# First norm of a diffusion transformer layer: order of weight loads, of the first product rounds, and who scales the rows

## The edit

Shift weights are loaded first and stay in their four slots; all eight scale tiles get slots of their own and are loaded behind them. On VectorE the scale of latent row k and the low half of row k - 1 of chunk 0 alternate; the context scales follow. The rows are multiplied by the root on GpSimd, and gain and shift are applied by ScalarE, in one pass for the high half and one in place. TensorE takes the plain products of group 0 and then of group 1 with chunk 0, row by row, before the sums of chunks 1 and 2. The second group of `w1_raw` is loaded ahead of the other chunks. The splits of the eight plain weight pieces get buffers of their own (`plain_hi`, `plain_lo`) in place of the ring; a few addresses move.

```diff
         def ada_a_load(sp, k):
             if k >= 4:
-                sp.wait_ge(ada_mul, (k - 3) * 2)
-            sp.dma_start(ada_a_w[:, k % 4], w_ada[k]).then_inc(ada_a_in[k // 2 % 2], 16)
+                sp.wait_ge(shift_mm, DK)
+            sp.dma_start(ada_a_w[:, k], w_ada[k]).then_inc(ada_a_in[k // 2], 16)
...
         def ada_load(sp, n):
             if n == 0:
                 sp.wait_ge(b_lo_s, B_LOWS)
+                sp.wait_ge(p_mm, 2 * PLAIN)
...
         def shift_vector(dve):
             dve.wait_ge(shift_mm, DK + 1)
             dve.tensor_tensor(mods[:, 0], bank[:, 1, 0:2 * DK].rearrange("p (k c) -> p k c", c=2), bada_sb[:, 0],
-                              ALU.add).then_inc(gains_done, 1)
-            dve.wait_ge(gains_done, 2)
+                              ALU.add).then_inc(gains_done, 2)
+            link(dve, "dve", dve.scalar_tensor_tensor(out=gain_pre[:, 0], in0=bada_sb[:, 1], scalar=1.0,
+                                                      in1=pre_sb[:, 0], op0=ALU.add, op1=ALU.mult))
 
         def modulation(dve, out, w, by, junk):
             dve.tensor_tensor_reduce(out=junk, in0=w, in1=by, scale=1.0, scalar=0.0, op0=ALU.mult, op1=ALU.add,
                                      accum_out=out).then_inc(ada_mul, 1)
 
-        def ada_a_tile(dve, k):
+        def ada_a_tile(dve, k, c):
+            n = DK * c + k
             if k == 0:
-                dve.wait_ge(cond_silu, 5)
-            dve.wait_ge(ada_a_in[k // 2 % 2], 32 * (k // 4 + 1))
-            for c in range(2):
-                if 2 * k + c >= 2:
-                    dve.wait_ge(ada_mul, 2 * k + c - 1)
-                modulation(dve, mods[:, 1, k, c:c + 1], ada_a_w[:, k % 4], cond_all[c][:, :], ada_a_junk[:, c])
+                dve.wait_ge(cond_silu, 3 + 2 * c)
+            dve.wait_ge(ada_a_in[k // 2], 32)
+            if n:
+                dve.wait_ge(ada_mul, n)
+            modulation(dve, mods[:, 1, k, c:c + 1], ada_a_w[:, k], cond_all[c][:, :], ada_a_junk[:, :])
+
+        def latent_scale(dve, k):
+            dve.wait_ge(ada_mul, k + 1)
+            dve.scalar_tensor_tensor(out=gain_pre[:, 0, k, 0:1], in0=mods[:, 1, k, 0:1], scalar=pre_sb[:, 0, k, 0:1],
+                                     in1=gain_pre[:, 0, k, 0:1], op0=ALU.mult, op1=ALU.add).then_inc(scale_s, 1)
+
+        def context_scale(dve):
+            dve.wait_ge(ada_mul, 2 * DK)
+            link(dve, "dve", dve.tensor_tensor(mods[:, 1, :, 1], mods[:, 1, :, 1], pre_sb[:, 0, :, 1], ALU.mult))
+            dve.tensor_tensor(gain_pre[:, 0, :, 1], gain_pre[:, 0, :, 1], mods[:, 1, :, 1], ALU.add).then_inc(scale_s, 1)
...
+            if q == 2 and k == 0:
+                pe.wait_ge(n1_root, 2)
...
-        def n1_scale(dve, q, k):
+        def n1_scale(pool, q, k):
             if k == 0:
-                dve.wait_ge(n1_root, q + 1)
-            c, x = int(q == 1), n1_x(q, k)
-            dve.scalar_tensor_tensor(out=x, in0=x, scalar=gain_pre[:, 0, k, c:c + 1], in1=n1_rstd(q), op0=ALU.mult,
-                                     op1=ALU.mult).then_inc(n1_scaled, 1)
+                pool.wait_ge(n1_root, q + 1)
+            x = n1_x(q, k)
+            pool.tensor_tensor(x, x, n1_rstd(q), ALU.mult).then_inc(n1_scaled, 1)
 
         def n1_high(act, q, k):
             act.wait_ge(n1_scaled, DK * q + k + 1)
-            c = int(q == 1)
-            act.activation(n1_split(q, k)[0], n1_x(q, k), ACT.Identity, bias=mods[:, 0, k, c:c + 1]).then_inc(b_hi_s, 1)
+            act.wait_ge(scale_s, k + 1 if q == 0 else DK + 1)
+            act.wait_ge(gains_done, 2)
+            c, x = int(q == 1), n1_x(q, k)
+            by, shift = gain_pre[:, 0, k, c:c + 1], mods[:, 0, k, c:c + 1]
+            act.activation(n1_split(q, k)[0], x, ACT.Identity, bias=shift, scale=by)
+            act.activation(x, x, ACT.Identity, bias=shift, scale=by).then_inc(b_hi_s, 1)
 
         def n1_low(dve, q, k):
             dve.wait_ge(b_hi_s, DK * q + k + 1)
-            c = int(q == 1)
             hi, lo = n1_split(q, k)
-            dve.scalar_tensor_tensor(out=lo, in0=n1_x(q, k), scalar=mods[:, 0, k, c:c + 1], in1=hi.bitcast(F32),
-                                     op0=ALU.add, op1=ALU.subtract).then_inc(b_lo_s, 1)
-
-        def n1_shift(act, q, k):
-
-            act.wait_ge(b_lo_s, DK * q + k + 1)
-            if q == 2 and k < 4:
-                act.wait_ge(t_s, 1)
-            x = n1_x(q, k)
-            act.activation(x, x, ACT.Identity, bias=mods[:, 0, k, 0:1]).then_inc(n1_shifted, 1)
+            dve.tensor_tensor(lo, n1_x(q, k), hi.bitcast(F32), ALU.subtract).then_inc(b_lo_s, 1)
...
-            if n == 1:
-                sp.wait_ge(n1_stat, DK * 3)
...
-        PLAIN_BANK = ((0, 2, 3, 4), (0, 2, 1, 5))
-
-        def plain_block(pe, n, tile, h, beside=lambda k: None):
+            return (plain_hi[g], plain_lo[g]) if g < 8 else (s_hi[g % RING], s_lo[g % RING])
+
+        PLAIN_BANK = ((0, 2, 3, 4), (1, 5, 0, 2))
+
+        def plain_step(pe, n, tile, h, k):
 
             acc = bank[:, PLAIN_BANK[n][tile + 2 * h]]
-            if n and h == 0:
+            if n and h and k == 0:
                 pe.wait_ge(silu_s, tile + 1)
-            for k in range(DK):
-                if k % 4 == 0:
-                    pe.wait_ge(s_lo_s, entry(n, 2 * tile + k // 4) + 1)
-                if n == 0:
-                    pe.wait_ge(b_lo_s, 2 * DK * h + k + 1)
-                w_hi, w_lo = s_of(n, 2 * tile + k // 4)
-                last = split3(pe, acc, (w_hi[:, k % 4], w_lo[:, k % 4]), n1_split(2 * h, k), k == 0, k == DK - 1)
-                beside(k)
-            last.then_inc(p_mm, 1)
+            if k % 4 == 0:
+                pe.wait_ge(s_lo_s, entry(n, 2 * tile + k // 4) + 1)
+            pe.wait_ge(b_lo_s, 2 * DK * h + k + 1)
+            w_hi, w_lo = s_of(n, 2 * tile + k // 4)
+            last = split3(pe, acc, (w_hi[:, k % 4], w_lo[:, k % 4]), n1_split(2 * h, k), k == 0, k == DK - 1)
+            if k == DK - 1:
+                last.then_inc(p_mm, 1)
...
-                    pe.wait_ge(uo_s, {0: 1, 1: 2, 2: 4, 5: 3}[i])
+                    pe.wait_ge(uo_s, {0: 2, 1: 1, 2: 3, 5: 4}[i])
...
         def first_tensor(pe):
-            def context_sums(k):
-                for i in range(2):
-                    if k < 4:
-                        n1_sum(pe, 1, 2 * k + i)
-
-            plain_block(pe, 0, 0, 0, beside=context_sums)
-            plain_block(pe, 0, 1, 0, beside=lambda k: n1_sum(pe, 2, k))
-            context_product(pe, 0, 0)
-            context_product(pe, 0, 1)
-            plain_block(pe, 0, 0, 1)
-            plain_block(pe, 0, 1, 1)
-            plain_block(pe, 1, 0, 1)
-            plain_block(pe, 1, 0, 0)
-            context_product(pe, 1, 0)
-            plain_block(pe, 1, 1, 1)
-            plain_block(pe, 1, 1, 0)
-            context_product(pe, 1, 1)
+            for n in range(2):
+                for k in range(DK):
+                    for tile in range(2):
+                        plain_step(pe, n, tile, 0, k)
+            for q in (1, 2):
+                for k in range(DK):
+                    n1_sum(pe, q, k)
+            for tile in range(2):
+                context_product(pe, 0, tile)
+            for k in range(DK):
+                for tile in range(2):
+                    plain_step(pe, 0, tile, 1, k)
+            for tile in range(2):
+                context_product(pe, 1, tile)
+            for tile in range(2):
+                for k in range(DK):
+                    plain_step(pe, 1, tile, 1, k)
...
-                act.wait_ge(p_mm, steps_before(n + 1) if n else 4)
+                act.wait_ge(p_mm, steps_before(n + 1) if n else 6)
...
             act.preload_act_table_set("silu_and_others")
-            s_high(act, 1, 0)
             silu_plain(0, 0, 1)
             silu_plain(1, 0, 2)
+            for q in (1, 2):
+                for k in range(DK):
+                    n1_high(act, q, k)
             silu_ctx(0)
-            for k in range(4, DK):
-                n1_shift(act, 2, k)
-            s_high(act, 1, 1)
             t_high(act, 3)
-            s_high(act, 1, 2)
-            silu_plain(0, 1, 5)
-            s_high(act, 1, 3)
-            for k in range(4):
-                n1_shift(act, 2, k)
-            silu_plain(1, 1, 6)
+            silu_plain(0, 1, 7)
+            silu_plain(1, 1, 8)
             t_high(act, 5)
-            for k in range(4, DK):
-                n1_shift(act, 0, k)
             s_high(act, 2, 0)
             t_high(act, 6)
             s_high(act, 2, 1)
...
-                dve.wait_ge(p_mm, steps_before(1) + (2, 1, 4, 5)[b])
+                dve.wait_ge(p_mm, (3, 11, 12, 4)[b])
...
             t_sum(dve, 3)
-            s_low(dve, 1, 0)
-            s_low(dve, 1, 1)
             t_low(dve, 3)
             t_sum(dve, 4)
-            s_low(dve, 1, 2)
-            s_low(dve, 1, 3)
             t_sum(dve, 5)
             for i in range(4):
                 s_sum(dve, 2, i)
```

(157 more changed lines are left out.)

## What the kernel has to compute

```python
D_MODEL, SEQ, CTX_LEN, D_FF = 1024, 1024, 256, 2816

def rmsnorm(x, g):
    xf = x.astype(jnp.float32)
    y = xf * lax.rsqrt(jnp.mean(xf * xf, axis=-1, keepdims=True) + EPS)
    return (y * g.astype(jnp.float32)).astype(x.dtype)

def modulate(h, shift, scale):
    return h * (1 + scale[:, None, :]) + shift[:, None, :]

def ffn_sublayer(x, g_pre, g_post, shift, scale, gate, w_in, w_out):
    h = modulate(rmsnorm(x, g_pre), shift, scale)
    a, b = jnp.split(h @ w_in, 2, axis=-1)
    y = (jax.nn.silu(a) * b) @ w_out
    return x + MACARON_WEIGHT * gate[:, None, :] * rmsnorm(y, g_post)

# m_lat: nine vectors of silu(c) @ w_ada + b_ada; m_ctx: the same of c_ctx
h_lat = ffn_sublayer(x, norm_pre[0], norm_post[0], m_lat[0], m_lat[1], m_lat[2], ffn1_w_in, ffn1_w_out)
h_ctx = ffn_sublayer(ctx, norm_pre[0], norm_post[0], m_ctx[0], m_ctx[1], m_ctx[2], ffn1_w_in, ffn1_w_out)
```

## The kernel as it stood

| what | us |
|---|---|
| time, median of 2 runs (1317.3 to 1317.66) | 1317.48 |
| profiled execution, its own time | 1312.53 |
| its span, slowest core (2) | 1310.7 |
| spans of all cores | 1301.3 to 1310.7 |
| TensorE busy (PE) | 1248.7, 95% |
| VectorE busy (DVE) | 918.8, 70% |
| ScalarE busy (ACT) | 545.1, 42% |
| GpSimd busy (POOL) | 249.9, 19% |

### Profiler output for the unedited kernel

The page is one execution under the profiler, slowest core; times in us unless marked ns, Lnnn a source line. Parts: engine busy times, 40 slices in busy tenths (PEclk is TensorE's granted clock), DMA queues, the critical chain, the costliest instruction groups (busy, mean ns, idle before and its releaser), DMA issues. The chain is left out here.

```text
span 1310.7 us, 17162 instructions; the slowest of 8 cores (1301.3 to 1310.7 us)
## 1 busy us (share of the span) xinstructions
PE 1248.7 (95%) x6326; PEld 1024.7 (78%) x6326; DVE 918.8 (70%) x1373; ACT 545.1 (42%) x854; POOL 249.9 (19%) x358
## 2 busy tenths in 40 slices
PE   7799799899999999999999999999989999997998
PEld 2378688788888888888888888889768887576886
DVE  2868587877888888788756565888773342556886
ACT  3464222223223223223355454375464334446775
POOL 0035333343343333343300020000002100000000
PEclk9899999899999999999999999999999999998999
DMA  9522765755756766666699775587421000175992
GB/s 285 175 89 97 233 219 159 259 161 200 236 202 212 227 206 217 209 216 210 226 278 290 234 240 166 159 254 244 161 81 49 1 17 1 24 266 200 333 341 105
DMA packets 94277, 245.04 MB, mean 187 GB/s; under 512 B 11633, under 2 KB 25329, under 8 KB 91249
## 3 DMA queue, kind: packets, MB, share of 16 engines
q1 hardware_dynamic: 86450, 220.86, 52.2%
q0 software_dynamic: 7744, 23.08, 5.5%
HBM read 205.87 MB, written 38.03 MB: 186 GB/s over the span
## 5 line engine op out<-in xcount | busy, mean ns | idle before, releaser
L61 PE MATMUL bank<-b_hi,s_hi 128*128 128x512 f32 x624 | 247.9, 397 | 4.5 <-DVE b_lo L651 3.8
L62 PE MATMUL bank<-b_lo,s_hi 128*128 128x512 f32 x624 | 243.6, 390 | 0.0
L63 PE MATMUL bank<-b_hi,s_lo 128*128 128x512 f32 x624 | 243.2, 390 | 0.0
L61 PEld LDWEIGHTS bank<-b_hi,s_hi 128*128 128x128 f32 x624 | 117.6, 188 | 30.5 <-issue 4.3
L63 PEld LDWEIGHTS bank<-b_hi,s_lo 128*128 128x128 f32 x624 | 117.3, 188 | 24.7
L62 PEld LDWEIGHTS bank<-b_lo,s_hi 128*128 128x128 f32 x624 | 117.6, 188 | 24.1 <-issue 1.7
L365 DVE CUSTOM_DVE_ANT_0 ada_w<-ada_w,cond_context 128x1024 f32<-128x1024 f32 x80 | 99.3, 1242 | 41.8 <-DMA ada_w<-in_w_ada 41.4
L61 PE MATMUL bank<-yu_hi,yw_hi 128*128 128x512 f32 x308 | 120.5, 391 | 2.8 <-DVE yu_lo L1292 2.8
L61 PE MATMUL bank<-bc_hi,s_hi 128*128 128x256 f32 x352 | 103.7, 295 | 17.1 <-DVE v L1013 8.4
L63 PE MATMUL bank<-yu_hi,yw_lo 128*128 128x512 f32 x308 | 119.9, 389 | 0.0
L62 PE MATMUL bank<-yu_lo,yw_hi 128*128 128x512 f32 x308 | 119.9, 389 | 0.0
(11 more groups left out here) (333 smaller groups left out, 2795.9 us busy)
## 6 DMA issues: line engine op xcount, KB each, us to landing
ada_w<-in_w_ada SPq DMA_DIRECT2D x80, 512.0 KB, 4.3
w_raw<-in_f_in SPq DMA_DIRECT2D x44, 512.0 KB, 6.1
g_raw<-in_f_in SPq DMA_DIRECT2D x11, 2048.0 KB, 12.1
yu_raw<-u_op SPq DMA_DIRECT2D x77, 256.0 KB, 4.6
w2s<-in_f_out POOLq DMA_DIRECT2D x88, 128.0 KB, 3.6
w_s<-w2s POOLq DMA_DIRECT2D x44, 256.0 KB, 4.2
u_op<-v SPq DMA_DIRECT2D x44, 256.0 KB, 5.0
yw_raw<-w_s SPq DMA_DIRECT2D x44, 256.0 KB, 3.6
```

What stands on the lines that cost most here:

```text
L61: pe.matmul(acc, w[0], x[0], start=start, stop=False)
L62: pe.matmul(acc, w[0], x[1], start=False, stop=False)
L63: return pe.matmul(acc, w[1], x[0], start=False, stop=stop)
```

## Expected

The prediction took VectorE's chain of Strassen differences, started by the last normalised chunk, to set the end: 1317.5 us plus 12 for its later end, less 2 for vanished TensorE waits, 1327.5 us, range 1315 to 1339.

## Timing with the edit

Change in run time: +1.2%.

| | before | after |
|---|---|---|
| time, median, us | 1316.33 (10 runs) | 1329.65 (11 runs) |
| ratio after to before, 95% interval | | 1.0115 (1.009 to 1.014) |
| profiled execution, its own time, us | 1312.53 | 1332.07 |
| its span, slowest core, us | 1310.7 (core 2) | 1330.3 (core 1) |
| TensorE busy, us | 1248.7 | 1253.3 |

A forecast was written before the change was run, and what follows sets the result against it.

The forecast's parts named there:

- an earlier first product gains nothing by itself: First feed-forward stage: products start about 9 us earlier, but the end moves with the moment the last chunk is normalised.
- The place of the sums, then ScalarE's queue: After the second round near 72 us: sums and roots about 12 us, then ScalarE's two passes per row, 18 to 19 us.
- The chain of differences behind them: VectorE, after the last normalised rows: about 28.5 us instead of 33, its end going from 121 to about 133.5 us.
- TensorE's stop for a low half of weights at 149.5 us: First feed-forward stage: TensorE's late stop, after 3.68 us of waiting, is set by VectorE's late chain of differences.
- only VectorE's chain sets the end: First feed-forward stage: VectorE's chain, from first Strassen difference to last low half, sets the end; TensorE idles about 11 us.
- The delay of the last rows: Last normalised rows of the later chunks: ready near 105 us against 88.
- The 2 us taken off for waits of TensorE that vanish: Total time: 2 us less because waits on TensorE vanish, against 12 us added by the later chain.
- GpSimd may add a few microseconds: Row scaling, now on GpSimd: it can add a few microseconds to the total.

## Looking back

### Why the prediction was right in its size, and where a step missed

**The main cause.** The sums of squares of the context chunk and of the second latent chunk were put behind both plain rounds of the first chunk (the products of weight groups 0 and 1 with it). With only these sums moved up between the two rounds, all the rest of the change kept, the kernel took 1316.84 us, 1.0012 times the kernel before (0.9991 to 1.0032), against 1.0115 for the whole change. The last normalised rows came at 97 us in place of 110 (89 before), and TensorE's stop ahead of the products of the context chunk was 3.5 us in place of 13.2 (2.6 before).

**That an earlier first product gains nothing by itself.** Right. The first product came 5.2 us sooner (forecast: 9), and the kernel became 1.15% slower.

**The place of the sums, then ScalarE's queue.** The mechanism was right: the second round held the sums back, the root came after them, and ScalarE then worked without a pause. Its size was too small. The first round was forecast to end at 57 us and ended at 60.4, the second at 72 and ended at 75.0; the sums and roots behind them were taken at 12 us and took 13.7, so that the last root ended at 88.7 us and not near 84. ScalarE's 32 passes were forecast at 18 to 19 us and took 19.2. The last rows were forecast for 105 us, and the first Strassen difference, which needs them, started at 111.

**The chain of differences behind them.** VectorE makes four differences of the latent rows and their low halves, from the first difference to the last low half. Forecast at 28.5 us, this took 29.1 (111.0 to 140.1). Its end moved from 121.2 to 140.1 us, by 19 us and not by about 12. TensorE's stop for a low half of weights at 149.5 us, which the prediction tied to this end, moved with it, to 167.4 us; by the code and the traces the tie is the loads of later scale weights, which start only at that end.

**The step that failed: that only VectorE's chain sets the end.** The prediction saw TensorE idle ahead of the context products and gave that stop no price. It was 13.2 us, and TensorE then had 35.3 us of plain products until the first Strassen product, which then waited 1.0 us for VectorE: two chains of the same length within 1 us. Taking away ScalarE's second pass over the later rows brought the differences forward by 5.5 us (median of the cores) and the kernel was as slow as ever (1.013), since the last low half then waited for TensorE. Filling the stop with 52 matmuls that nothing needs, to hold TensorE's clock up, left the ratio at 1.0114: it shortened its products by 1.7 us and brought the first Strassen product forward by no more than 0.5 us, since TensorE then waited for VectorE. The sums delay both chains, which is why moving them gave back the loss, within 0.3%.

**The total.** Forecast 1327.5 us, measured 1329.65, which is in part luck: errors in both directions met. The delay of the last rows was taken too short (17 us, where it was 21 to 23). But not all of the delay reached the point where both chains meet, the first Strassen product, which came only 13 to 14 us late. In the kernel before TensorE was the later one there: it ran without a stop from 77.95 us and began that product at 123.73, after VectorE's last low half at 121.15. And of the 21 to 23 us by which the context products came later, TensorE made up 11, because two blocks of 5.5 us now lie ahead of them. The 2 us taken off for waits of TensorE that vanish were not seen: its stop of 3.68 us for a low half of weights became one of 2.24, and ahead of it stood new ones of 1.00 and 3.24 us. At the last group of this sublayer the kernel was 15 us behind (631.7 against 616.6 us, medians of the cores, one execution each).

**That GpSimd may add a few microseconds.** It did not by its own pace: its rows were always ready ahead of ScalarE. It did by slowing VectorE: the eight context low halves took 1064 ns on average beside it and 444 ns with the scaling on VectorE. Removing that alone gave nothing (1.0122), because ScalarE's two passes, 0.98 us for a row, held the same rows back. With both removed the stop fell from 13.2 to 8.2 us and the meeting point of the chains came 4.4 us sooner; whether the whole kernel gained as much was not settled by its few runs.

### What to carry to other kernels

An engine that starts its products earlier brings nothing if the small reductions on which every later stage waits are queued behind them: put them ahead of work that nobody waits for. Before pricing a delay on one chain, follow the second chain to the point where they meet; here a remedy for either one alone was worth nothing, and one reordering of what feeds both was worth 13 us. Look for work that an engine gives to a neighbour while it is idle itself: VectorE waited 20 us here while GpSimd scaled rows, and then was slowed by it. Here, though, taking the work back brought the first Strassen product forward only once ScalarE's second pass was gone too. And look at single instructions before explaining a mean: the mean of 1064 ns is made of instructions of 0.41 to 1.48 us.

### What the runs showed of the hardware

- A VectorE subtraction of 128x256 with both inputs in SBUF takes 444 ns on average while GpSimd does no scaling. Beside GpSimd's multiplies of 128x512 the two engines take turns, one instruction of each, as the timeline of the changed kernel shows:

```profile
96.66 1.44 POOL L648 TENSOR_TENSOR x<-x,n_r 128x512 f32<-128x512 f32 x1
96.90 1.48 DVE L662 TENSOR_TENSOR bc_lo<-x_ctx,bc_hi 128x256 fp32r<-128x256 f32 x1
98.06 1.45 POOL L648 TENSOR_TENSOR x<-x,n_r 128x512 f32<-128x512 f32 x1
```

- In that stretch both start an instruction every 1.41 us, four subtractions in a row at 1.48 us each; GpSimd's started 1.22 us apart before VectorE began, and VectorE's last two, when GpSimd had finished, took 0.41 us. So VectorE pays about 1 us for each of its instructions and GpSimd about 0.2 us. The Trainium skill's page "SBUF — State Buffer", section "Who interferes with whom", calls the shared ports an exclusive lock. The trace agrees: VectorE ended no more than one subtraction for each instruction of GpSimd.
- After the stop of 13.2 us the granted clock of TensorE was 0.56 from 100 to 105 us, where it was 1.00 with the stop filled by matmuls. Its matmuls of 128x256 started 0.21 us apart up to 104.4 us and 0.12 us apart behind it: the lower and then the upper of its two levels (1.2 and 2.4 GHz). It cost 1.7 us of TensorE's time.
- A ScalarE pass over 128x512 with gain and shift from SBUF is 804 ns, where the one with a shift alone was 717 ns; the former start 0.71 us apart back to back.
